# q's products by quarters of the rows, and modulation rows combined by transposes

## Chip, cores and metric

One core of one Trainium2 chip runs the whole kernel. The metric is the device time of one execution in microseconds (us), as the median of several runs. A difference of about 0.2% is what a measurement of this kernel can tell from none.

## What is computed

One step of a two-layer network on 256 tokens (128 of a prompt, 128 of a sample) with a model width of 2048. Only the part that the change touches is shown: the modulation vectors, the first normalisation and the three projections of layer 0.

```python
def ada_mod(cond, w, b):                       # w: (2048, 6 * 2048), one per layer
    m = jax.nn.silu(cond) @ w + b
    return jnp.split(m[:, None, :], 6, axis=-1)  # shift, scale, gate, twice
def rms_norm(x, g):
    xf = x.astype(jnp.float32)
    y = xf * lax.rsqrt(jnp.mean(xf * xf, axis=-1, keepdims=True) + NORM_EPS)
    return (y * g.astype(jnp.float32)).astype(x.dtype)
def modulate(h, shift, scale):
    return h * (1 + scale) + shift
...
    x = x + gate * f(modulate(rms_norm(x, g), shift, scale))   # f: attention, SSD mixer or MLP
    qkv = (h @ w_qkv).reshape(b, L, 3, NA_HEADS, NA_HEAD_DIM)  # the first thing attention does
```

The last two code lines are a summary of the reference's sub-layer. There are two condition vectors, one for the prompt and one for the sample.

## The kernel before

**Weights arrive in chunks.** All weights, 628 chunks in a fixed order, pass through a ring of four buffers `raw`. One chunk is 512 rows by 512 columns (1 MB, as four blocks of 128 rows, `kt`). SyncE (SP in the profile) issues one transfer per chunk (line 378) and waits ahead of it until the chunk four places earlier has left its buffer. Chunks are of two types.

- A weight chunk (type `L`) is split into two parts. ScalarE (ACT) writes the rounded part `w_hi` (line 505, two instructions of half a chunk), VectorE (DVE) the remainder `w_lo` (line 795, two instructions). Both have two slots, so the split of chunk k waits until TensorE (PE) has read chunk k-2. Its buffer is free once `w_lo` is written. TensorE then runs 64 products over the 256 token columns, held as a high and a low half in `HL` (lines 1202, 1203, 1205; the trace counts them as 32 rows of matmul, since one row can stand for two). Four column blocks of 128 go to banks 0 to 3.
- A modulation chunk (type `M`) is not split. TensorE multiplies it with the condition vectors as it lies (line 1185), into four strips of 32 rows in bank 7 (`MROW`). Its buffer is free once TensorE has read it.

**Groups.** Four chunks of one type give 512 output columns, a group. A group of weights ends with the evacuation of the four banks: ScalarE copies the right half of a bank to `U` (line 549), VectorE adds the left half (line 871), and one VectorE step (`finish`) writes the result where it is needed. A group of modulation chunks ends on three engines: ScalarE copies the strips to `m_rows` (line 535), TensorE combines them with a small selecting matrix `comb` (line 1235, four products), and VectorE adds the bias (line 847). There are 48 modulation groups, 192 chunks.

**Phases.** The first phase (`mod`) has eight modulation groups and nothing else: the shift and scale of the first normalisation. Then come the first normalisation (`norm`, lines 564 to 577 on ScalarE, 893 to 917 on VectorE, 1249 on TensorE) and the phases q, k, v and wo, with four mixed groups each: modulation and weight chunks in turn, M L M L M L M L. Up and down projections of the first MLP follow by quarters; `up0_0` to `up0_3`, `down0_0` and `down0_1` are mixed, so 40 groups are mixed in all. `down0_2` and `down0_3` and everything of layer 1 have weight chunks alone.

**Order within a mixed group.** It is written out by hand and is the same on every engine in each group. ScalarE splits the group's weight chunks, then the first weight chunk of the next group, then copies the strips to `m_rows`, then evacuates the four banks. TensorE runs the last weight chunk in block order (all of bank 0, then bank 1, 2, 3), then combines the strips, then starts on the next group. TensorE's combining waits for `m_rows_in`, the semaphore of ScalarE's copy.

Of the kernel before, what the change touches and what calls it, by code (L numbers as in the profile page):

```python
# [29 lines left out]
P = 128  # L30
# [23 lines left out]
PAT = {  # L54
    "M": [("M", q) for q in range(4)],
    "L": [("L", q) for q in range(4)],
    "LM": [(t, q) for q in range(4) for t in ("M", "L")],
    "L8": [("L", q) for q in range(8)],
}
# [20 lines left out]
class Phase:  # L80


    def __init__(self, name, kind, pat, n, w=None, k0=0, c0=0, mod=None, operand=None, width=CH_N, **more):
        self.name, self.kind, self.pat, self.n = name, kind, pat, n
        self.w, self.k0, self.c0, self.mod, self.operand, self.width = w, k0, c0, mod, operand, width
        self.more = more
        self.chunks = PAT[pat]
        self.m = len(self.chunks)
        self.last_q = max(q for _, q in self.chunks)

    def col0(self, rep):

        return mix_col(*MIX[rep]) if self.kind == "mix" else rep * self.width


def layout(ins):

    (mod_w, w1, w2, wqkv, wo, w_in, w_out) = (ins[k] for k in (
        "mod_w", "mlp_w1", "mlp_w2", "na_wqkv", "na_wo", "ssm_w_in", "ssm_w_out"))
    ph = [Phase("mod", "mod", "M", 8, mod=(0, 0))]  # L100
    for j, kind in enumerate("qkv"):
        ph.append(Phase(kind, kind, "LM", 4, w=wqkv[0], c0=j * D, mod=(0, 8 + 4 * j), operand="HL"))
    ph.append(Phase("wo", "res", "LM", 4, w=wo[0], mod=(0, 20), operand="HID", layer=0, gate=2 * KT))
    for layer in range(2):
        if layer == 1:
            ph.append(Phase("dt", "dt", "L", 1, w=w_in[0], c0=D_INNER + XBC_TILES * P, operand="HL", width=P))
            ph.append(Phase("mix", "mix", "L", len(MIX), w=w_in[0], c0=0, operand="HL"))
            ph.append(Phase("wout", "res", "L8", 4, w=w_out[0], operand="YY", layer=1, gate=2 * KT))
        for quarter in range(N_QUARTERS):
            ph.append(Phase(f"up{layer}_{quarter}", "w1", "L" if layer else "LM", 4, w=w1[layer], c0=quarter * D,  # L110
                            mod=None if layer else (1, 4 * quarter), operand="HL"))
            late = layer == 0 and quarter < 2
            ph.append(Phase(f"down{layer}_{quarter}", "res", "LM" if late else "L", 4, w=w2[layer], k0=quarter * KT,
                            mod=(1, 16 + 4 * quarter) if late else None, operand="HID", layer=layer, gate=5 * KT))
    t = g = mg = 0
    for p in ph:
        p.T0, p.G0, p.M0 = t, g, mg
        t += p.m * p.n
        g += p.n if "L" in p.pat else 0
        mg += p.n if "M" in p.pat else 0  # L120
    return ph


def chunk_source(ins, p, col0, typ, q):

    if typ == "M":
        layer, g0 = p.mod
        view = ins["mod_w"][layer].rearrange("(t p) n -> p t n", p=P)
        return view[:, 4 * q:4 * q + 4, bass.ds(g0 * CH_N + col0, CH_N)]
    view = p.w.rearrange("(t p) n -> p t n", p=P)  # L130
    return view[:, p.k0 + 4 * q:p.k0 + 4 * q + 4, bass.ds(p.c0 + col0, p.width)]


def program(nc, ins, outs):
    ph = layout(ins)
    by_name = {p.name: p for p in ph}
    N_CHUNKS = ph[-1].T0 + ph[-1].m * ph[-1].n
    owner = [p for p in ph for _ in range(p.m * p.n)]
    typ_of = [p.chunks[c % p.m][0] for p in ph for c in range(p.m * p.n)]
    nth = [typ_of[:T].count(typ_of[T]) for T in range(N_CHUNKS)]  # L140
    l_chunks = [T for T in range(N_CHUNKS) if typ_of[T] == "L"]

# [4 lines left out]
    def by_block(p, c):  # L147


        typ, q = p.chunks[c]  # L150
        return typ == "L" and (q == p.last_q or (q == 0 and p.pat != "LM") or p.width < CH_N)

    def read_count(T, u):

        p = owner[T]
        return 4 * nth[T] + 4 if by_block(p, (T - p.T0) % p.m) else 4 * nth[T] + 2 * (u + 1)

    ctx = ExitStack()
    with ctx:
# [48 lines left out]
        comb = sb("comb", [P, 2])  # L208
# [37 lines left out]
        STAT, MCOL, MROW = bank[5], bank[6], bank[7]  # L246
# [17 lines left out]
        rin = sem("rin")  # L264
        xin = sem("xin")
# [32 lines left out]
        G_END = {p.name: p.G0 + p.n for p in ph if "L" in p.pat}  # L298
        block = ctx.enter_context(nc.Block())

        def runs(eng, p, body):

            if p.n <= 2:
                for i in range(p.n):
                    body(i, 0)
                return
            for i in range(p.n):
                body(i, 0)

        def first_splits(p):  # L310


            if p.pat == "LM":
                return {0: ((), (2,)), 1: ((), (3, 4)), 2: ((), (5, 6)), 3: ((), (7,))}
            return {0: ((), ()), 1: ((), ()), 2: ((2,), ()), 3: ((3,), ())}

        after_norm = {1, 5, 13, 16}
        mix, wout = by_name["mix"], by_name["wout"]

        def mix_T(rep, c):  # L320

            return mix.T0 + 4 * rep + c
# [4 lines left out]
        def first_l(p):  # L327
            return [t for t, _ in p.chunks].index("L") if "L" in p.pat else None

        def split_ahead(k, rep):  # L330

            p = ph[k]
            if rep + 1 < p.n:
                return p.T0 + (rep + 1) * p.m + first_l(p) if "L" in p.pat else None
            if k + 1 == len(ph) or (k + 1 in after_norm and first_l(ph[k + 1])):
                return None
            return ph[k + 1].T0 + first_l(ph[k + 1])


        @block.sync  # L340
        def _(sp):
# [22 lines left out]
            for p in ph:  # L364
                def body(rep, shift, p=p):

                    col0 = p.col0(rep)
                    for c, (typ, q) in enumerate(p.chunks):
                        T = p.T0 + rep * p.m + c
                        if T >= RAW_SLOTS:  # L370

                            if typ_of[T - RAW_SLOTS] == "L":
                                sp.wait_ge(lo_ready, 2 * (nth[T - RAW_SLOTS] + 1))
                            else:
                                sp.wait_ge(m_read, nth[T - RAW_SLOTS] + 1)
                        n = p.width if typ == "L" else CH_N
                        dst = raw[:, T % RAW_SLOTS, 0:CH_KT * n].rearrange("p (t n) -> p t n", t=CH_KT)
                        sp.dma_start(dst, chunk_source(ins, p, col0, typ, q)).then_inc(raw_in[T % RAW_SLOTS], 16)
                        h = rep - SCAN0
                        if p.kind == "mix" and h >= 0:  # L380
                            if c == 0 and h % 2:
                                load_ea(h // 2)
                            if c == 1:
                                load_units(h)
                runs(sp, p, body)
# [3 lines left out]
        def _(pool):  # L389

            c = ins["consts"]
            pool.dma_start(ident[:, :], c[:, 0, :]).then_inc(cin, 16)
            pool.dma_start(comb[:, :], c[:, 5, 0:2]).then_inc(cin, 16)
# [1133 lines left out]
```

## Time and profile before

| | us |
|---|---|
| median of three runs | 3014.55 (3012.49 to 3018.74) |
| the profiled execution | 3016.7 |
| its span, first to last instruction | 3014.9 |
| TensorE busy | 2895.7 (96%) |
| VectorE busy | 1723.4 (57%) |
| ScalarE busy | 1335.8 (44%) |
| TensorE's mean granted clock | 0.977 of full |
| bytes moved by DMA | 697.71 MB, mean 231 GB/s |

TensorE is busy nearly all the time from the first product of q on. Ahead of that lies the opening of about 130 us, in which it has little to do: modulation chunks arrive and are used one by one. A busy share says when an engine had an instruction in it, not that the instruction ran at full rate; the granted clock beside it says which of the two clock levels it ran at.

### The profile page before, as it was taken

The numbers are of one execution on the slowest core, as the hardware profiler recorded it, in microseconds if no ns is written. First come the engines' busy times: TensorE is split into PE (matmuls) and PEld (weight loads), VectorE is DVE, ScalarE is ACT, GpSimd is POOL, SyncE is SP. The second block draws the span as 40 slices with busy tenths as digits, with TensorE's granted clock in tenths as the row PEclk, the third lists the DMA queues.
The fourth block names the chain that finished last, engine by engine and source line by source line (L and its number), as shares of the span: only waits on it lengthen the run. The fifth ranks groups of instructions, "written<-read, shape, count | busy, mean of one in ns | idle before, by whom it ended". The sixth has DMA issues, their size and how long they took to land. (4 is left out here: it accounts for less than half of the span.)

```text
span 3014.9 us, 41445 instructions
## 1 busy us (share of the span) xinstructions
PE 2895.7 (96%) x17295; PEld 2360.0 (78%) x17295; DVE 1723.4 (57%) x2471; ACT 1335.8 (44%) x1929; POOL 77.2 (3%) x94
## 2 busy tenths in 40 slices
PE   5799998989999999999979999999999999999997
PEld 2477777767777777877868888888877888888886
DVE  1344345465444554655577777877556666666665
ACT  0233335343333333433446777777443444444443
POOL 2000000000000000000000001121000000000000
PEclk7799999999999999999989999999999999999999
DMA  9888883868888888578447767674554565565652
GB/s 340 294 291 300 305 305 131 303 239 296 299 300 305 304 300 302 199 266 286 140 153 224 227 215 228 209 231 168 190 173 140 185 193 193 180 199 182 188 190 83
DMA packets 378570, 697.71 MB, mean 231 GB/s; under 512 B 12192, under 2 KB 55392, under 8 KB 377360
## 3 DMA queue, kind: packets, MB, share of 16 engines
q1 hardware_dynamic: 373568, 676.38, 65.8%
q0 software_dynamic: 4816, 18.69, 1.8%
q8 instruction: 137, 2.24, 0.3%
q14 instruction: 49, 0.40, 0.0%
HBM read 686.50 MB, written 8.52 MB: 231 GB/s over the span
## 5 line engine op out<-in xcount | busy, mean ns | idle before, releaser
L795 DVE TENSOR_TENSOR w_lo<-raw,w_hi 128x1024 fp32r<-128x1024 f32 x872 | 1037.1, 1220 | 954.9 <-ACT w_hi L505 954.2
L1203 PE MATMUL bank<-HL,w_hi 128*128 128x512 f32 x4368 | 1424.8, 401 | 48.9 <-DVE HL L899 44.6
L505 ACT ACTIVATE w_hi<-raw 128x1024 fp32r<-128x1024 f32 x872 | 884.2, 1048 | 1187.5 <-PE bank L1203 552.9
L1203 PE MATMUL bank<-HID,w_hi 128*128 128x512 f32 x2560 | 819.1, 397 | 0.0
L1203 PEld LDWEIGHTS bank<-HL,w_hi 128*128 128x128 f32 x4368 | 682.7, 190 | 150.1 <-issue 98.8
L1202 PE MATMUL bank<-HL,w_lo 128*128 128x256 f32 x2184 | 610.9, 280 | 0.0
L1205 PE MATMUL bank<-HL,w_lo 128*128 128x256 f32 x2184 | 609.3, 279 | 0.0
L1202 PEld LDWEIGHTS bank<-HL,w_lo 128*128 128x128 f32 x2184 | 412.8, 189 | 100.5
L1205 PEld LDWEIGHTS bank<-HL,w_lo 128*128 128x128 f32 x2184 | 413.9, 190 | 87.7
L1203 PEld LDWEIGHTS bank<-HID,w_hi 128*128 128x128 f32 x2560 | 394.4, 189 | 40.8 <-issue 39.4
L1202 PE MATMUL bank<-HID,w_lo 128*128 128x256 f32 x1280 | 356.5, 278 | 0.0
L1205 PE MATMUL bank<-HID,w_lo 128*128 128x256 f32 x1280 | 355.3, 278 | 0.0
L1202 PEld LDWEIGHTS bank<-HID,w_lo 128*128 128x128 f32 x1280 | 240.3, 188 | 58.4
L1205 PEld LDWEIGHTS bank<-HID,w_lo 128*128 128x128 f32 x1280 | 240.7, 188 | 52.8
L871 DVE TENSOR_TENSOR U<-bank,U 128x256 f32<-128x256 f32 x417 | 164.2, 420 | 164.7 <-ACT U L549 164.5
L549 ACT ACTIVATE U<-bank 128x256 f32<-128x256 f32 x417 | 150.7, 383 | 236.8 <-PE bank L1203 220.7
L1185 PE MATMUL bank<-raw,cond_w 128*32 128x512 f32 x1536 | 220.9, 652 | 18.2 <-DMA raw<-in_mod_w 17.5
L1185 PEld LDWEIGHTS bank<-raw,cond_w 128*32 128x32 f32 x1536 | 31.9, 111 | 83.0 <-DMA raw<-in_mod_w 47.3
L837 DVE SCALAR_TENSOR_TENSOR X<-U,modv,X 128x128 f32<-128x128 f32 x320 | 87.6, 347 | 0.8
L535 ACT ACTIVATE m_rows<-bank 128x512 f32<-128x512 f32 x48 | 27.9, 582 | 92.9 <-PE bank L1185 92.9
L1235 PEld LDWEIGHTS bank<-comb,m_rows 128*128 128x128 f32 x384 | 52.8, 202 | 18.1 <-ACT m_rows L535 16.3
L1235 PE MATMUL bank<-comb,m_rows 128*128 128x2 f32 x384 | 49.7, 251 | 5.7 <-ACT m_rows L535 5.7
(201 smaller groups left out, 1253.2 us busy)
## 6 DMA issues: line engine op xcount, KB each, us to landing
raw<-in_mlp_w SPq DMA_DIRECT2D x256, 1024.0 KB, 5.5
raw<-in_mod_w SPq DMA_DIRECT2D x192, 1024.0 KB, 5.1
raw<-in_ssm_w_in SPq DMA_DIRECT2D x80, 1024.0 KB, 5.2
raw<-in_na_wqkv SPq DMA_DIRECT2D x48, 1024.0 KB, 7.2
raw<-in_ssm_w_out SPq DMA_DIRECT2D x32, 1024.0 KB, 5.0
raw<-in_na_wo SPq DMA_DIRECT2D x16, 1024.0 KB, 7.5
bc_prompt<-ac_scratch SPq DMA_DIRECT2D x16, 512.0 KB, 8.5
bc_sample<-ac_scratch SPq DMA_DIRECT2D x16, 512.0 KB, 8.4
```

What stands on the lines that cost most here:

```text
L505: nc.scalar.activation(w_hi[:, k % 2, u * n:(u + 1) * n], raw[:, T % RAW_SLOTS, u * n:(u + 1) * n], ACT.Copy).then_inc(hi_ready, 1)
L535: nc.scalar.activation(m_rows[:, :], MROW[:, :], ACT.Copy).then_inc(m_rows_in, 1)
L549: i = nc.scalar.activation(U[:, b, :], bank[b][:, TOK:2 * TOK], ACT.Copy)
L795: nc.vector.tensor_tensor(w_lo[:, k % 2, s], raw[:, T % RAW_SLOTS, s], w_hi[:, k % 2, s], ALU.subtract).then_inc(lo_ready, 1)
L837: i = nc.vector.scalar_tensor_tensor(xt, U[:, b, r * SEQ:(r + 1) * SEQ], gt, xt, ALU.mult, ALU.add)
L871: i = nc.vector.tensor_tensor(U[:, b, :], bank[b][:, 0:TOK], U[:, b, :], ALU.add)
L1185: i = nc.tensor.matmul(MROW[32 * kt:32 * kt + 32, :], cond_w[:, at:at + 32], raw[:, T % RAW_SLOTS, kt * CH_N:(kt + 1) * CH_N], start=q == ...
L1202: nc.tensor.matmul(bank[b][:, 0:TOK], lo, a[:, 0:TOK], start=False, stop=False)
L1203: i = nc.tensor.matmul(bank[b][:, :], hi, a, start=first, stop=last)
L1205: i = nc.tensor.matmul(bank[b][:, 0:TOK], lo, a[:, 0:TOK], start=False, stop=False)
L1235: i = nc.tensor.matmul(MCOL[:, 2 * b:2 * b + 2], m_rows[:, b * P:(b + 1) * P], comb[:, :], start=True, stop=True)
```

## The change

The phase `mod` shrinks from eight groups to two, which give shift and scale for the first quarter (512) of the 2048 rows. The other six are spread over q: q is worked off by quarters of the contracted rows. For each quarter there are four weight chunks, one per 512 output columns, each a group of its own with its own evacuation, and the result is added up in `qT` on VectorE. Among the weight chunks of quarter k stand the eight modulation chunks that quarter k+1 needs, as M M M L, M M M L, M M L, L. The last quarter has its four weight chunks alone. The first normalisation is done by quarters, too, with ScalarE applying scale and shift (`first_operand`).

Since q now takes six modulation groups instead of four, and the opening two instead of eight, four groups are left over. They go to `down0_2`, which becomes mixed. The number of mixed groups in k, v, wo and the MLP is 40 now; it was 36 there, with 4 more in q.

The modulation strips alternate between banks 7 and 4. They are combined by four transposes with the identity, and VectorE sums the strips. The combining no longer stands behind the group. In a mixed group it stands in the middle of the last weight chunk, behind bank 1; in q it stands behind the second modulation chunk of the next group, or behind bank 1 of a weight chunk, whichever comes first. The first weight chunk of the MLP is now split ahead, as in other phases.

The loads of the condition vectors, the identity and the tokens move from GpSimd's queue (POOL) to ScalarE's. The attention tables are loaded during q and prepared on VectorE during k.

The core of the diff (on ScalarE, then VectorE, then TensorE):

```diff
+    ph = [Phase("mod", "mod", [pat("MMMM")] * 2)]
+    quarters = [pat(m + "L", k) for k in range(4) for m in (("MMM", "MMM", "MM", "") if k < 3 else ("",) * 4)]
+    ph.append(Phase("q", "q", quarters, w=wqkv[0], c0=0, operand="HL"))
...
+            ph.append(Phase(f"down{layer}_{quarter}", "res", [mixed if layer == 0 and quarter < 3 else plain] * 4,
...
-        STAT, MCOL, MROW = bank[5], bank[6], bank[7]
+        STAT, MCOL, MROW = bank[5], bank[6], (bank[7], bank[4])
...
+            q_phase = ph[1]
+            for rep in range(16):
+                k, g = rep // 4, rep % 4
+                split(split_ahead(1, rep))
+                for mg in rows_done(q_phase, rep):
+                    copy_rows(mg)
+                if g == 3 and k < 3:
+                    first_operand(k + 1)
+                gi = q_phase.G0 + rep
+                for b in range(4):
+                    act.wait_ge(w_read, 4 * nth[l_T(q_phase, rep, 0)] + b + 1)
+                    if gi:
+                        act.wait_ge(group_out, gi)
+                    nc.scalar.activation(U[:, b, :], bank[b][:, TOK:2 * TOK], ACT.Copy).then_inc(evac, 1)
...
+                        if rep < 4:
+                            i = nc.vector.tensor_scalar(qT[:, tiles, :], Uall, float(P) ** -0.5, None, ALU.mult)
+                        else:
+                            i = nc.vector.scalar_tensor_tensor(qT[:, tiles, :], Uall, float(P) ** -0.5, qT[:, tiles, :],
+                                                               ALU.mult, ALU.add)
...
+                                if b == 1:
+                                    combine()
...
-                    if "M" in p.pat:
-
-                        pe.wait_ge(m_rows_in, p.M0 + 1 + s)
-                        pe.wait_ge(mod_out, p.M0 + 1 + s)
-                        for b in range(4):
-                            i = nc.tensor.matmul(MCOL[:, 2 * b:2 * b + 2], m_rows[:, b * P:(b + 1) * P], comb[:, :],
-                                                 start=True, stop=True)
-                        i.then_inc(m_cols, 1)
...
+                i.then_inc(m_read, 1)
+                if m % 4 == 1:
+                    combine()
+                read[0] = m + 1
+
+            def combine():
+
+                if combined[0] == read[0] // 4:
+                    return
+                mg = combined[0]
+                combined[0] += 1
+                pe.wait_ge(m_rows_in, mg + 1)
+                pe.wait_ge(mod_out, mg + 1)
+                for b in range(4):
+                    i = nc.tensor.transpose(MCOL[:, b * P:(b + 1) * P], m_rows[:, b * P:(b + 1) * P], ident[:, :])
+                i.then_inc(m_cols, 1)
```

**TensorE at the end of a mixed group, before.** A row is an instruction with its line, result, operands and the semaphores that it waits for. `w_hi` and `w_lo` rows are products of a weight chunk, `raw,cond_w` of a modulation chunk, `comb,m_rows` the combining.

```order
L1205 MATMUL bank<-HL,w_lo 128x256
L1202 MATMUL bank<-HL,w_lo 128x256
L1203 MATMUL bank<-HL,w_hi 128x512
L1235 MATMUL bank<-comb,m_rows 128x2 [waits mod_out,m_rows_in]
L1235 MATMUL bank<-comb,m_rows 128x2 x3
L1185 MATMUL bank<-raw,cond_w 32x512 [waits m_rows_in,raw_in0]
```

TensorE after the change, at the middle of the last weight chunk of a mixed group of k:

```order
L1265 MATMUL bank<-HL,w_hi 128x512 x2
L1267 MATMUL bank<-HL,w_lo 128x256
L1264 MATMUL bank<-HL,w_lo 128x256
L1265 MATMUL bank<-HL,w_hi 128x512
L1325 MATMUL bank<-ident,m_rows 128x128 [waits mod_out,m_rows_in]
L1325 MATMUL bank<-ident,m_rows 128x128 x3
L1265 MATMUL bank<-HL,w_hi 128x512
```

The combining moved from behind the chunk's last product to behind its second column block, two blocks earlier, with the same wait.

**TensorE in the first quarter of q, after**, from the end of the quarter's first weight chunk to the start of its second:

```order
L1265 MATMUL bank<-HL,w_hi 128x512
L1308 MATMUL bank<-raw,cond_w 32x512 [waits raw_in0]
L1308 MATMUL bank<-raw,cond_w 32x512 x3
L1308 MATMUL bank<-raw,cond_w 32x512 [waits m_rows_in,raw_in1]
L1308 MATMUL bank<-raw,cond_w 32x512 x3
L1308 MATMUL bank<-raw,cond_w 32x512 [waits raw_in2]
L1308 MATMUL bank<-raw,cond_w 32x512 x3
L1325 MATMUL bank<-ident,m_rows 128x128 [waits mod_out,m_rows_in]
L1325 MATMUL bank<-ident,m_rows 128x128 x3
L1265 MATMUL bank<-HL,w_hi 128x512 [waits lo_ready,bank_free,oper]
```

The combining of a group stands between the third modulation chunk and the weight chunk behind it, so that weight chunk queues behind the wait for `m_rows_in`.

**ScalarE in the same place of q, after**: the evacuation of the first weight chunk (`U`), the split of the third (`w_hi`), the copy of the strips (`m_rows`), the evacuation of the second, and the split of the fourth.

```order
L620 ACTIVATE U<-bank 128x256 [waits w_read] x4
L501 ACTIVATE w_hi<-raw 128x1024 [waits w_read,raw_in2]
L501 ACTIVATE w_hi<-raw 128x1024 [waits w_read]
L547 ACTIVATE m_rows<-bank 128x512 [waits m_cols,m_read]
L620 ACTIVATE U<-bank 128x256 [waits group_out,w_read] x4
L501 ACTIVATE w_hi<-raw 128x1024 [waits w_read,raw_in3]
```

In before's q, the same stretch of ScalarE has four splits to each copy and evacuation:

```order
L505 ACTIVATE w_hi<-raw 128x1024 [waits w_read,raw_in3]
L505 ACTIVATE w_hi<-raw 128x1024 [waits w_read]
L505 ACTIVATE w_hi<-raw 128x1024 [waits w_read,raw_in1]
L505 ACTIVATE w_hi<-raw 128x1024 [waits w_read]
L535 ACTIVATE m_rows<-bank 128x512 [waits m_cols,m_read]
L549 ACTIVATE U<-bank 128x256 [waits group_out,w_read] x4
```

The copy still stands behind the split of the next group's weight chunk; in q a group now is a single weight chunk, and the chunk split ahead is the one behind two more modulation chunks.

## Rows read from the trace of the kernel before

**Rows 1.** Busy by stretch: PE, PEld, DVE, ACT, POOL; granted clock, DMA share, GB/s.
```profile
80.00:100.00 20.00, 15.00 (x80) 4.42 (x80) 0.24 (x2) 1.19 (x2) 0.00 (x0) 0.62 1.05 387
...
1208.08:1297.44 89.36, 89.36 (x514) 77.78 (x513) 54.19 (x76) 38.17 (x47) 0.00 (x0) 1.00 0.57 191
```
**Rows 2.** Timeline of TensorE at the opening's end: start, us, engine, line, operation, count, idle before.
```profile
105.18 1.93 PE L1185 MATMUL bank<-raw,cond_w 128*32 128x512 f32 x8 [0.78 <-DMA raw<-in_mod_w]
107.89 1.93 PE L1185 MATMUL bank<-raw,cond_w 128*32 128x512 f32 x8 [0.77 <-DMA raw<-in_mod_w]
...
112.27 8.83 PE L1249 MATMUL bank<-SQ,one 128*128 128x256 f32 x32
...
129.28 0.79 PE L1203 MATMUL bank<-HL,w_hi 128*128 128x512 f32 x1 [6.55 <-DVE HL L899]
...
136.62 1.07 PE L1185 MATMUL bank<-raw,cond_w 128*32 128x512 f32 x8
137.62 0.50 PE L1203 MATMUL bank<-HL,w_hi 128*128 128x512 f32 x1
```
**Rows 3.** Timeline of TensorE at ends of mixed groups.
```profile
241.85 0.95 PE L1235 MATMUL bank<-comb,m_rows 128*128 128x2 f32 x8
242.72 0.64 PE L1185 MATMUL bank<-raw,cond_w 128*32 128x512 f32 x4
...
263.05 1.06 PE L1185 MATMUL bank<-raw,cond_w 128*32 128x512 f32 x8
269.73 0.95 PE L1235 MATMUL bank<-comb,m_rows 128*128 128x2 f32 x8
...
297.61 0.95 PE L1235 MATMUL bank<-comb,m_rows 128*128 128x2 f32 x8
...
1408.18 0.95 PE L1235 MATMUL bank<-comb,m_rows 128*128 128x2 f32 x8
```
**Rows 4.** Timeline of ScalarE at the same ends.
```profile
265.05 2.01 ACT L505 ACTIVATE w_hi<-raw 128x1024 fp32r<-128x1024 f32 x2 [4.76 <-DMA raw<-in_na_wqkv]
266.96 0.58 ACT L535 ACTIVATE m_rows<-bank 128x512 f32<-128x512 f32 x1
...
294.10 2.01 ACT L505 ACTIVATE w_hi<-raw 128x1024 fp32r<-128x1024 f32 x2 [6.01 <-DMA raw<-in_na_wqkv]
296.01 0.58 ACT L535 ACTIVATE m_rows<-bank 128x512 f32<-128x512 f32 x1
...
1402.73 0.58 ACT L535 ACTIVATE m_rows<-bank 128x512 f32<-128x512 f32 x1
```
**Rows 5.** Two transfers issued one after the other at 122.79: KB, us to landing.
```profile
raw<-in_mod_w SPq DMA_DIRECT2D x1, 1024.0 KB, 4.9
raw<-in_na_wqkv SPq DMA_DIRECT2D x1, 1024.0 KB, 7.2
```
**Rows 6.** Groups of instructions on the page: out<-in, count, busy us, mean ns.
```profile
L795 DVE TENSOR_TENSOR w_lo<-raw,w_hi 128x1024 fp32r<-128x1024 f32 x872 | 1037.1, 1220 | 954.9 <-ACT w_hi L505 954.2
L871 DVE TENSOR_TENSOR U<-bank,U 128x256 f32<-128x256 f32 x417 | 164.2, 420 | 164.7 <-ACT U L549 164.5
L549 ACT ACTIVATE U<-bank 128x256 f32<-128x256 f32 x417 | 150.7, 383 | 236.8 <-PE bank L1203 220.7
```
**Rows 7.** Timeline of VectorE and ScalarE: first normalisation, and eight scale-and-bias steps later.
```profile
121.64 1.75 DVE L893 RECIPROCAL rbc<-rbc 128x256 f32<-128x256 f32 x1 [3.97 <-ACT rbc L564]
126.91 1.06 ACT L577 ACTIVATE HL<-SQ 128x1024 fp32r<-128x1024 f32 x1 [5.30 <-DVE SQ L917]
1629.97 2.44 ACT L670 ACTIVATE bc_prompt<-bc_prompt,ac_tok 128x128 f32<-128x128 f32 x8
```
**Rows 8.** Timeline of TensorE: four transposes in the SSD scan, and what follows.
```profile
1660.13 0.60 PE L1395 MATMUL bank<-ident,ROOM 128*128 128x128 f32 x4
1660.57 0.39 PE L1396 MATMUL bank<-ROOM 128*128 128x128 f32 x2
```
**Rows 9.** The transposes' line by itself: durations in ns (min/median/max), first and last start.
```profile
L1395 PE MATMUL bank<-ident,ROOM x64: 270/272/273, 1633.2 to 2043.2; 128*128 128x128 f32 x64
```

More of the change, by code:

```diff
@@ L52, with pat @@
 N_QUARTERS = DFF // D
[L54 to L59, printed above, removed]
+MODS = ([(0, g) for k in range(4) for g in (k, 4 + k)] + [(0, g) for g in range(8, 24)] + [(1, g) for g in range(24)])
+def pat(s, k=0):
+    chunks = []
+    for typ in s:
+        chunks.append((typ, k))
+        k += typ == "L"
+    return chunks
 MIX = [("B", 0), ("C", 0), ("x", 0), ("x", 1), ("x", 2), ("B", 1), ("x", 3), ("C", 1), ("x", 4), ("z", 0),
@@ L362, in load_ea @@
                         sp.dma_start(ea[64 * e:64 * e + 64, d, :, :], src).then_inc(ea_in, 16)
[L364 to L385, printed above, removed]
+            for T in range(N_CHUNKS):
+                p, rep, c = where[T]
+                typ, q = p.groups[rep][c]
+                if T >= RAW_SLOTS:
+                    if typ_of[T - RAW_SLOTS] == "L":
+                        sp.wait_ge(lo_ready, 2 * (nth[T - RAW_SLOTS] + 1))
+                    else:
+                        sp.wait_ge(m_read, nth[T - RAW_SLOTS] + 1)
+                n = p.width if typ == "L" else CH_N
+                dst = raw[:, T % RAW_SLOTS, 0:CH_KT * n].rearrange("p (t n) -> p t n", t=CH_KT)
+                sp.dma_start(dst, chunk_source(ins, p, rep, typ, q, nth[T])).then_inc(raw_in[T % RAW_SLOTS], 16)
+                h = rep - SCAN0
+                if p.kind == "mix" and h >= 0:
+                    if c == 0 and h % 2:
+                        load_ea(h // 2)
+                    if c == 1:
+                        load_units(h)
         @block.gpsimd
@@ L851, in body @@
[L851 to L859 removed]
+                for rep in range(p.n):
+                    ls = p.l_at(rep)
+                    for j in range(1, len(ls)):
+                        if j == (1 if len(ls) < len(p.groups[rep]) else 2) and rep:
+                            if p.kind != "mix":
+                                finish(rep - 1)
+                            for mg in rows_done(p, rep - 1):
+                                mod_bias(mg)
+                        if rep or k not in after_norm:
+                            split(l_T(p, rep, j))
@@ new lines, in _, with beside_q @@
+            mod_bias(0)
+            dve.wait_ge(rms_root, 1)
+            link(nc.vector.reciprocal(rbc[:, :], rbc[:, :]))
+            times_root(0)
+            mod_bias(1)
+            scale_ready(0)
+            first_low(0)
+            split(l_T(ph[1], 0, 0))
+            def beside_q(rep, c):
+                k, g = rep // 4, rep % 4
+                for mg in rows_done(ph[1], rep):
+                    mod_bias(mg)
+                    if mg % 2:
+                        scale_ready(k + 1)
+                if k < 3 and g == 0:
+                    times_root(k + 1)
+                if k < 3 and g == 3:
+                    first_low(k + 1)
@@ L1251, in norm @@
                 norms[0] += 1
-            pe.wait_ge(cin, 32)
-            pe.wait_ge(rin, 16 * 14)
-            for s in range(4):
+            pe.wait_ge(cond_rows, 64)
+            nc.tensor.transpose(bank[0][:, 0:P], rows[:, 0, :], ident[:, :]).then_inc(par_t, 1)
+            pe.wait_ge(init, 1)
+            pe.wait_ge(cond_in, 1)
+            for T in range(4):
+                strips(T)
+            pe.wait_ge(rin, 16 * 11)
+            for s in range(1, 4):
                 i = nc.tensor.transpose(bank[0][:, s * P:(s + 1) * P], rows[:, s, :], ident[:, :])
```

417 lines of the change are left out of this document (211 added, 206 removed).

## Prediction

> **What bounds the kernel now.** I read the busy time by stretches first, since the 96% of TensorE is a mean over unlike parts. In 80 to 100 us TensorE has work in 15 of 20 us at a granted clock of 0.62 while the transfers run at 387 GB/s; in 1208 to 1297 us it is busy all the time at full clock and the transfers have room (57%) [rows 1]. So the opening hangs on transfers and everything behind it on TensorE. The timeline of TensorE gives the opening's shape: modulation chunks follow each other at 107.89 - 105.18 = 2.71 us, and the first product of q starts at 129.28 [rows 2]. The ends of the mixed groups give the pace behind it: 297.61 - 269.73 = 27.88 us per group [rows 3]. A modulation chunk takes 137.62 - 136.62 = 1.00 us of it [rows 2], the combining 242.72 - 241.85 = 0.87, and from the last modulation chunk to the combining are 269.73 - 263.05 = 6.68 [rows 3], so the last weight chunk has 5.68. The other three have (27.88 - 4.00 - 0.87 - 5.68) / 3 = 5.78. The k phase starts at 242.72 [rows 3]: that is the mark against which the new q is measured.
>
> The change takes 24 modulation chunks out of an opening where TensorE is half idle. It pays with a wait in a new place: TensorE's combining now stands ahead of work that is ready. What comes ahead of that wait decides the result, so I follow it first.
>
> **Term 1, the mixed groups of k, v, wo and the MLP.** Removed per group: the combining behind the group, 0.87, less 0.10 that the last weight chunk gains (5.78 instead of 5.68): 0.77. Added: four transposes. Four such take 0.60 in the SSD scan, but the next instruction starts 1660.57 - 1660.13 = 0.44 after them [rows 8], so 0.44. Without a wait the change would save 0.33 per group.
>
> But the transposes stand behind block 1 of the last chunk and need ScalarE's copy. In the group that ends at 269.73 (the first of k), the last chunk starts at 263.05 + 1.00 = 264.05 and is through two of its four blocks 2.84 later, at 266.89. ScalarE starts the copy at 266.96 and ends it at 267.54 [rows 4]: TensorE would stand for 0.65. The copy is late because the split ahead of it waits for its transfer (4.76 us idle at 265.05 [rows 4]). That transfer is issued when a buffer comes free, in step with TensorE, so a standing TensorE doesn't make it earlier. In the group ending at 297.61 the copy ends at 296.59, where two blocks are through at 294.77: 1.82. In the last mixed group (1408.18) it ends 2.03 ahead: no wait [rows 3, 4]. Over the 36 groups from k on that are mixed before, this difference is zero in 4, 0.5 to 1.0 in 19, and 1.1 to 2.8 in 13; the mean is 1.02. Before, 2.84 us more of products covered it.
>
> Per group: -0.77 + 0.44 + 1.02 = +0.69; times 36: **+25 us**. Bounds: -0.33 each if no wait shows (-12), +1.3 each if every copy were as late as the slow ones (+47).
>
> The Trainium skill ("TensorE: Matmul & The Clock Gate", Part 4: PE-mode transpose) prices one 128x128 transpose inside a kernel at about 275 ns. By that price four would be an estimate of 1.1 us, and 36 groups some 24 us dearer than by my 0.44. The trace agrees on the length of one, 0.272 us [rows 9], and shows that four follow each other faster than that, 0.60 in all [rows 8]; I go by the rows.
>
> **Term 2, the four groups moved into `down0_2`.** Now sixteen weight chunks take 89.36 us there at full clock [rows 1]. As four mixed groups they take 4 x (27.88 + 0.69) = 114.3: **+25 us**. Bounds: +21 without the wait, +28.
>
> **Term 3, the opening.** First product of q, now at 129.28. The new one: eight modulation chunks and two token tiles of the same size, ten transfers at 2.71, the first landing 4.9 after its issue [rows 2, 5]: about 30 us. TensorE is through with the eighth at 32; the norm's products take up to 8.83 more [rows 2]: 41. Then a chain: square root 0.5 (an estimate by the evacuation of the same size, 0.38 [rows 6]), reciprocal 1.75 [rows 7], the multiply by the root 1.22 (the size of [rows 6], first row), scale and shift of the quarter 0.6 (an estimate, half of that multiply for three small steps), eight scale-and-bias steps on ScalarE 2.4, the high half 1.06 [rows 7], the low half 1.22, and half a weight chunk's remainder 1.22 [rows 6]. Together 10: **first product at 51**. The first chunk after such a pause runs partly at the lower clock level: 136.62 - 129.28 = 7.34 instead of 5.78 [rows 2]. So its end is at 58.3.
>
> **Term 4, a quarter of q.** Let t be the end of the fourth modulation chunk of a quarter, the first in the second M M M L.
> - Reading it frees the buffer for the seventh modulation chunk; the eighth and the third weight chunk go out as chunks five and six are read, at t+1 and t+2. Landing: t+4.9 [rows 5], then 2.7 for each that follows [rows 2]: the third weight chunk at t+10.3.
> - ScalarE splits it (266.96 - 265.05 = 1.9), then copies the strips (0.58) [rows 4]: t+12.8. Until then TensorE stands at the transposes, behind which the second weight chunk queues, ready or not. It had done its three modulation chunks at t+2.0, so **10.8 us of idle**.
> - Transposes 0.44, second weight chunk 7.34 (lower clock again), two modulation chunks 2.0, third weight chunk with transposes 6.2 (their copy is in time, since ScalarE needs only a chunk that landed long ago), fourth 5.78: t+34.6.
> - Meanwhile four loads for the next quarter go out from t+21.6: the fourth of them, a weight chunk, lands at t+21.6 + 4.9 + 3 x 2.7 = t+34.6. ScalarE splits it (1.9), does eight scale-and-bias steps (2.44) and the high half (1.06) [rows 7]: t+40.0. VectorE's low half (1.22), then the first bank's addition (0.42) [rows 6], since the evacuation stands behind all that on ScalarE: t+41.8. TensorE has used the three modulation chunks by t+37.6: **another 4.2 us of idle**.
> - First weight chunk 5.78, first of the next three modulation chunks 1.0: the period is **48.6 us**, with 31.8 us of TensorE's work in it (8 x 1.0 + 4 x 5.78 + 2 x 0.44).
>
> The first t is 58.3 + 1.0 = 59.3, the third 156.5. The last quarter has no modulation chunks, and its first weight chunk lands early: it starts at t+36.5. Its four groups are bound by the chain of split, `finish` and evacuation: VectorE 2 x 1.22 + 1.22 + 4 x 0.42 = 5.3 in series with an evacuation of 0.38 [rows 6] and semaphores, about 6.1 each; end at t+36.5 + 24.2 = 217. Late loads, as in the slow third of the groups above, about 1.2 each in three or four places of the chain: +4. k starts at **221** instead of 242.7: **-22 us**. Bounds: -35 (no lower clock, TensorE done earlier with the norm) and -8 (lower clock behind both pauses of each quarter).
>
> **Term 5, the rest.** The first MLP weight chunk is split ahead in wo's last group, ahead of the squares of the next norm, and a later split now stands ahead of a low half on VectorE: +2 (one split of 1.9 [rows 4], bounds 0 and +4). VectorE's two passes over the attention table in k, the qT additions and the sum of strips lie on an engine that has half its time free (54 of 89 us busy [rows 1]): nothing. GpSimd's late loads share the transfers with the third quarter: 1 us, inside the bounds.
>
> Sum: +25 + 25 - 22 + 2 = **+30 us** on the profiled execution of 3016.7 (span 3014.9). The same difference on the median 3014.55 gives 3044.
>
> **Rivals.**
> 1. *The copies are in time* (not slower). If the group's next weight chunk lands 1 us earlier or more, the wait at the transposes is gone. Then term 1 is -12, term 2 +21: 3014.55 - 12 + 21 - 22 + 2 = **3004**. Against it: 32 of 36 groups have the copy late, and the transfer follows TensorE. For it: the loads are also re-timed by the change. Chance 0.12.
> 2. *q runs at the pace of its transfers.* Twelve chunks at 2.71 are 32.5 us, 16 less than my 48.6; three quarters give -48: **2996**. It needs the first pause (10.8) to be absent, so the wait order on ScalarE not to be what I read. Chance 0.07.
> 3. *The clock falls more often in q.* The opening shows 0.62 at 75% busy [rows 1]. If the modulation chunks and the first weight chunk behind the second pause also run at the lower level, 3 x 1.0 + 1.6 per quarter: +14, **3058**. Chance 0.13.
> 4. *Transposes without overlap.* One transpose by itself lasts 0.272 us [rows 9]; if four behind a wait don't overlap, they take 1.09 instead of 0.44, and 40 groups give +26: **3070**. Against it: four overlap in the scan [rows 8]. The price of the Trainium skill's page named above is this one. Chance 0.05.
>
> **How the numbers follow.** My forecast has 0.60, its own range 3026 to 3060; 0.03 is left for what I don't see. The 8-in-10 range takes in rival 3 above and reaches down to rival 1: 3003 to 3066; rival 2 and the upper end of rival 4 are left out. A measurement here tells 0.2%, 6 us, from no change. Slower: 0.60 + 0.13 + 0.05, less 0.03 for the forecast's lower edge and plus 0.01: 0.76. Faster: rivals 1 and 2 and 0.01: 0.20. Same: 0.04.
>
> **What would show it.** Right: in the profile of after, the first product of q stands near 51 us; TensorE shows three waits of about 11 us for `m_rows`, each at the third modulation chunk of the second M M M L, and three shorter ones for the operand; k starts near 221; a mixed group takes 28.6 us and the transposes show a wait for `m_rows` of 1 us in most groups; `down0_2` takes 114. Wrong: no wait at the transposes in the mixed groups (rival 1), a quarter of q near 33 us (rival 2), a clock well under 0.9 through q (rival 3), transposes over 0.8 us a group (rival 4).

## The result and the profile after

The changed kernel takes 3071.93 us (median of four runs, 3063.16 to 3076.78) against 3016.17 of the kernel before (now four runs): ratio 1.018, 95% interval 1.0168 to 1.0193. It is slower by 56 us, where +30 was forecast; 3071.93 lies above the range (3003 to 3066). The profiled execution has a span of 3069.2 against 3014.9 before: +54.3. Two runs at a lower clock throughout are left out of all figures: one of `e4_tables_late` (5753.94 us, granted clock 0.51) and one of the kernel before (4108.70, 0.65).

To find where these 54 us lie, take the last of VectorE's additions of each weight group (line 899, before line 871) as the group's end, and compare stage by stage:

| stage | before | after | difference | forecast |
|---|---|---|---|---|
| start to the end of q's last group | 242.89 | 235.86 | -7.0 | -22 |
| k to `up0_2`, 32 mixed groups | 965.42 | 999.53 | +34.1 | with `up0_3` and term 5: +27 |
| `down0_2`, four groups | 90.08 | 113.14 | +23.1 | +25 |
| `up0_3`, four mixed groups | 110.83 | 115.40 | +4.6 | (above) |
| `down0_3` to the end | 1605.7 | 1605.3 | -0.4 | 0 |

The first view is TensorE's waits: who is waited for, us in total, times, longest. In the kernel before, the combining's wait is

```profile
PE bank L1235 <- ACT m_rows L535: 5.7, 8, 0.7
```

and in the changed one the same wait, now of the transposes, heads the list:

```profile
PE bank L1325 <- ACT m_rows L547: 71.7, 41, 11.4
PE bank L1265 <- DVE HL L937: 41.1, 9, 8.9
PE bank L1265 <- DVE U L899: 12.0, 2, 6.3
```

The first line holds three waits of 11.3 us in q (34.0 together) and 37.7 us in the mixed groups: 0.94 for each of the 40. Two of the 40 have none; 27 have 0.4 to 1.2, eleven 1.5 to 2.2. One of the eleven, TensorE's timeline:

```profile
1198.64 0.40 PE L1265 MATMUL bank<-HL,w_hi 128*128 128x512 f32 x1
1201.00 1.10 PE L1325 MATMUL bank<-ident,m_rows 128*128 128x128 f32 x4 [1.96 <-ACT m_rows L547]
1201.75 0.78 PE L1265 MATMUL bank<-HL,w_hi 128*128 128x512 f32 x1
1202.33 0.41 PE L1267 MATMUL bank<-HL,w_lo 128*128 128x256 f32 x1
...
1204.82 0.28 PE L1264 MATMUL bank<-HL,w_lo 128*128 128x256 f32 x1
```

Behind the pause the same product takes 0.78 instead of 0.40 for about three microseconds. TensorE runs at the lower of its two clock levels, 1.2 instead of 2.4 GHz; the granted clock of this stretch is 0.50 (columns as in [rows 1]):

```profile
1201.75:1204.25 2.50, 2.50 (x10) 2.21 (x9) 0.82 (x3) 0.00 (x0) 0.00 (x0) 0.50 0.55 209
```

This happened behind five of the eleven longer pauses (at 432.64, 633.10, 910.37, 1201.00 and 1373.84) and behind none of the shorter ones; each time the transposes and the second half of the weight chunk together took about 1.5 us more than behind the others, where the half takes 2.97. ScalarE at that place:

```profile
1198.46 2.00 ACT L501 ACTIVATE w_hi<-raw 128x1024 fp32r<-128x1024 f32 x2 [5.96 <-DMA raw<-in_mlp_w]
1200.37 0.58 ACT L547 ACTIVATE m_rows<-bank 128x512 f32<-128x512 f32 x1
```

It had waited 5.96 us for a transfer, splits it, and only then copies: the order that was read for [rows 4]. In q the same thing is larger. TensorE and ScalarE in the first quarter:

```profile
61.02 2.78 PE L1308 MATMUL bank<-raw,cond_w 128*32 128x512 f32 x24
75.13 1.11 PE L1325 MATMUL bank<-ident,m_rows 128*128 128x128 f32 x4 [11.33 <-ACT m_rows L547]
```

```profile
72.59 2.00 ACT L501 ACTIVATE w_hi<-raw 128x1024 fp32r<-128x1024 f32 x2 [10.10 <-DMA raw<-in_na_wqkv]
74.50 0.58 ACT L547 ACTIVATE m_rows<-bank 128x512 f32<-128x512 f32 x1
```

And the stretches of the same place (columns as in [rows 1]):

```profile
61.00:75.00 14.00, 2.80 (x25) 0.68 (x24) 5.63 (x9) 3.90 (x8) 0.00 (x0) 0.74 0.83 300
75.00:87.00 12.00, 11.87 (x66) 9.04 (x67) 6.48 (x11) 3.99 (x8) 0.00 (x0) 0.87 0.17 49
```

While TensorE stands, the transfers run (83%, 300 GB/s); once it works, they stop (17%). Around the long pause of each of the first three quarters they take turns instead of overlapping. SyncE's issues show why the transfers stop:

```profile
62.14 1.23 SPq L381 DMA_DIRECT2D raw<-in_mod_w  x2
63.86 0.92 SPq L381 DMA_DIRECT2D raw<-in_na_wqkv  x2
83.78 1.78 SPq L381 DMA_DIRECT2D raw<-in_mod_w  x3
```

The buffers are filled in turn, and the next one holds a modulation chunk that TensorE reads only at 82.65, behind the weight chunk that waited with the transposes. For 19 us nothing is issued. Over the whole of q the granted clock is 0.82, and k starts at 234.74:

```profile
53.30:234.74 181.44, 129.45 (x705) 96.88 (x705) 85.39 (x130) 66.94 (x128) 5.97 (x9) 0.82 0.65 222
```

```profile
234.74 1.06 PE L1308 MATMUL bank<-raw,cond_w 128*32 128x512 f32 x8
```

### The profile page after: what moved, and what is told of

Read it like the earlier page. It is cut to its first block and busy times, and to the rows that moved or that the text cites. A ratio compares the mean times of both kernels' runs of the same rounds, so it can differ in the third digit from the quotient of the medians.

```text
span 3069.2 us, 41270 instructions
## 1 busy us (share of the span) xinstructions
PE 2886.5 (94%) x17103; PEld 2343.5 (76%) x17103; DVE 1755.6 (57%) x2551; ACT 1360.1 (44%) x2009; POOL 73.8 (2%) x87
## 5 line engine op out<-in xcount | busy, mean ns | idle before, releaser
L1265 PE MATMUL bank<-HL,w_hi 128*128 128x512 f32 x4368 | 1442.7, 405 | 65.5 <-DVE HL L937 41.1
L1265 PE MATMUL bank<-HID,w_hi 128*128 128x512 f32 x2560 | 828.3, 399 | 0.1
L1265 PEld LDWEIGHTS bank<-HL,w_hi 128*128 128x128 f32 x4368 | 691.6, 192 | 158.5 <-issue 94.9
L1264 PEld LDWEIGHTS bank<-HL,w_lo 128*128 128x128 f32 x2184 | 417.0, 191 | 102.1
L1267 PEld LDWEIGHTS bank<-HL,w_lo 128*128 128x128 f32 x2184 | 418.5, 192 | 88.2
L899 DVE TENSOR_TENSOR U<-bank,U 128x256 f32<-128x256 f32 x465 | 184.9, 419 | 228.0 <-ACT U L539 202.7
L539 ACT ACTIVATE U<-bank 128x256 f32<-128x256 f32 x401 | 145.2, 382 | 286.3 <-PE bank L1265 270.0
L1308 PE MATMUL bank<-raw,cond_w 128*32 128x512 f32 x1536 | 206.1, 615 | 7.8 <-DMA raw<-in_mod_w 7.1
L1325 PE MATMUL bank<-ident,m_rows 128*128 128x128 f32 x192 | 33.1, 298 | 71.7 <-ACT m_rows L547 71.7
L1325 PEld LDWEIGHTS bank<-ident,m_rows 128*128 128x128 f32 x192 | 21.6, 146 | 89.3 <-ACT m_rows L547 87.3
L620 ACT ACTIVATE U<-bank 128x256 f32<-128x256 f32 x64 | 21.3, 384 | 53.2 <-PE bank L1265 31.1
```

The costliest lines, as they stand in the source:

```text
L539: i = nc.scalar.activation(U[:, b, :], bank[b][:, TOK:2 * TOK], ACT.Copy)
L620: nc.scalar.activation(U[:, b, :], bank[b][:, TOK:2 * TOK], ACT.Copy).then_inc(evac, 1)
L899: i = nc.vector.tensor_tensor(U[:, b, :], bank[b][:, 0:TOK], U[:, b, :], ALU.add)
L1264: nc.tensor.matmul(bank[b][:, 0:TOK], lo, a[:, 0:TOK], start=False, stop=False)
L1265: i = nc.tensor.matmul(bank[b][:, :], hi, a, start=first, stop=last)
L1267: i = nc.tensor.matmul(bank[b][:, 0:TOK], lo, a[:, 0:TOK], start=False, stop=False)
```

## Experiment 1: the copy ahead of the split

The theory: both kinds of pause are a matter of order on ScalarE, whose copy needs nothing of the transfer that it queues behind. Its rival: the transfers set the pace, and the wait would show up elsewhere. `e1_copy_mixed` has the first half of this edit, `e2_copy_q` the second, `e3_copy_both` both.

```diff
@@ ScalarE, phase(): the mixed groups
                     nxt = split_ahead(k, rep)
+                    for mg in rows_done(p, rep):
+                        copy_rows(mg)
                     if nxt is not None:
                         split(nxt)
...
-                    for mg in rows_done(p, rep):
-                        copy_rows(mg)
@@ ScalarE, q
+                for mg in rows_done(q_phase, rep):
+                    copy_rows(mg)
                 split(split_ahead(1, rep))
-                for mg in rows_done(q_phase, rep):
-                    copy_rows(mg)
```

> The changed kernel, but in the mixed groups of k, v, wo and the MLP ScalarE copies the finished modulation rows ahead of the next weight chunk's split instead of behind it; q is left as it is. Theory A (the pause before the transposes is the order on ScalarE: the copy stands behind a split that waits for its transfer): the 0.94 us of pause per group go, and with them the drops to the lower clock behind the longer ones. A group without pause is 27.88 - 0.87 (combining) - 5.68 + (2.84 + 0.36 + 2.97) = 27.5 us, so 40 groups save about 1.1 to 1.3 us each: 3072 - 48 = 3024, between 3016 and 3030. Theory B (the pause is the pace of the transfers, the copy's place only shows it): the same time is then lost at the next first product, which waits for its low half: 3055 to 3072.

Measured: 3021.97 (3019.92 to 3023.76), 50 us less than the changed kernel; against the kernel before 1.002 (1.001 to 1.003). Theory A. In TensorE's timeline the transposes now follow the products without a gap:

```profile
312.98 0.40 PE L1265 MATMUL bank<-HL,w_hi 128*128 128x512 f32 x1
313.21 0.60 PE L1325 MATMUL bank<-ident,m_rows 128*128 128x128 f32 x4
313.56 0.48 PE L1265 MATMUL bank<-HL,w_hi 128*128 128x512 f32 x1
...
340.74 0.60 PE L1325 MATMUL bank<-ident,m_rows 128*128 128x128 f32 x4
```

and most groups last 27.53 (340.74 - 313.21), where 27.5 was worked out.

> The changed kernel, but in q alone ScalarE copies the modulation rows ahead of the split of the next weight chunk; the mixed groups are left as they are. Theory A (the three pauses of 11.3 us in q are a copy queued behind a split for a transfer that is not needed yet): a quarter is then bound by its loads and the operand chain, about 38 to 40 us instead of 52 to 53, so k starts near 195 to 200 instead of 234.7 and the time is 3072 - 37 = 3035, between 3027 and 3045. Theory B (q is held by its transfers and the operand chain, and the pause only moves to the first product of the next quarter): k starts at 225 or later and the time stays above 3060.

Measured: 3052.85 (3051.91 to 3053.57): 19 us less, between the two theories, so neither as stated. k starts at 215.1 instead of 234.7. Only the first of the three pauses is gone; the other two are still there with up to 8.1 us, because the copy now stands behind the evacuation of the group ahead, and that one behind the split of its own next chunk. ScalarE in the second quarter:

```profile
107.26 2.00 ACT L501 ACTIVATE w_hi<-raw 128x1024 fp32r<-128x1024 f32 x2 [12.19 <-DMA raw<-in_na_wqkv]
111.41 1.21 ACT L620 ACTIVATE U<-bank 128x256 f32<-128x256 f32 x4 [2.14 <-DVE qT L848]
112.48 0.63 ACT L547 ACTIVATE m_rows<-bank 128x512 f32<-128x512 f32 x1
```

> Both edits: the copy ahead of the split in q and in the mixed groups. Theory A: the two savings add, 3072 - 48 - 37 = 2987, between 2975 and 3003, which is under the kernel before. Theory B: above 3050.

Measured: 3000.65 (2999.18 to 3002.70), 0.9945 of the kernel before (0.993 to 0.996). The two savings add: 50 + 19 = 69, measured 71. The wait is down to what q keeps:

```profile
PE bank L1325 <- ACT m_rows L547: 15.6, 2, 8.1
```

## Experiment 2: the transposes alone

`e8_before_transposes` is the kernel before with one part of the change: transposes at the old place, behind the group.

```diff
                         for b in range(4):
-                            i = nc.tensor.matmul(MCOL[:, 2 * b:2 * b + 2], m_rows[:, b * P:(b + 1) * P], comb[:, :],
-                                                 start=True, stop=True)
+                            i = nc.tensor.transpose(MCOL[:, b * P:(b + 1) * P], m_rows[:, b * P:(b + 1) * P], ident[:, :])
```

VectorE sums the four strips ahead of the bias, as in the changed kernel.

> The kernel before with one part of the change alone: the modulation rows are combined by four transposes instead of four matmuls against the selection matrix, at the old place behind the group; VectorE's sum of strips comes with it. Theory A (the four transposes hold TensorE 0.41 us, the old combining 0.87): 40 mixed groups of q to the MLP, 0.46 each, give 18 us: 2998, between 2994 and 3003. Rival (at that place, with the pipeline empty behind them, four transposes take their single length of 0.27 each, 1.1 in all): 3016 + 9 = 3025.

Measured: 3000.01 (2995.80 to 3001.65), ratio 0.9947 (0.9931 to 0.9963): theory A. At the end of a group four transposes take 183.05 - 182.52 = 0.53 to the next instruction:

```profile
182.52 0.60 PE L1236 MATMUL bank<-ident,m_rows 128*128 128x128 f32 x4
183.05 0.64 PE L1186 MATMUL bank<-raw,cond_w 128*32 128x512 f32 x4
...
210.05 0.60 PE L1236 MATMUL bank<-ident,m_rows 128*128 128x128 f32 x4
```

The group lasts 27.53 here too (210.05 - 182.52), exactly as with the transposes in mid-chunk and no pause. So the move to block 1 brought nothing of its own: behind the group the copy had 2.84 us more cover.

## Experiment 3: what holds q

First the late loads of GpSimd. `e4_tables_late` is the changed kernel with them one quarter later:

```diff
-            pool.wait_ge(w_read, l_done(by_name["q"].t0[8]))
+            pool.wait_ge(w_read, l_done(by_name["q"].t0[12]))
```

> The changed kernel, but GpSimd's loads of the attention tables start when the last quarter of q starts, not at its third. Theory A (these loads push the third quarter's chunks: the fourth of them took 20.6 us from issue to landing instead of 11): the modulation chunks at 166.1 take 2.8 us again instead of 7.1 and the pause behind them starts and ends earlier, 9 us saved, 3063, between 3058 and 3068. Rival (the third quarter is held by something else, or the last quarter, which has fewer chunks to load, gives the same time back): 3069 to 3075.

Measured: 3068.94 (three runs, 3063.17 to 3069.95), against 3071.93 (3063.16 to 3076.78): the two can't be told apart, and the time lies between the two expectations. In the trace the third quarter's modulation chunks do take 2.78 instead of 7.11, but the pause behind them stays:

```profile
166.46 2.78 PE L1308 MATMUL bank<-raw,cond_w 128*32 128x512 f32 x24
180.72 1.12 PE L1325 MATMUL bank<-ident,m_rows 128*128 128x128 f32 x4 [11.48 <-ACT m_rows L547]
```

k starts at 230.9 instead of 234.7: 4 us, not 9.

Then the rest of q, on top of `e3_copy_both`. `e5_operand_first`: in the last group of a quarter, ScalarE and VectorE make the next operand and free the banks ahead of the next split. `e6_rows_later`: the first combining of a quarter moves behind block 1 of the next weight chunk. `e7_all`: both, with the tables late.

```diff
@@ e5, ScalarE (VectorE likewise)
-                split(split_ahead(1, rep))
-                if g == 3 and k < 3:
+                early = g == 3 and k < 3
+                if early:
                     first_operand(k + 1)
+                else:
+                    split(split_ahead(1, rep))
...  (evacuation)
+                if early:
+                    split(split_ahead(1, rep))
@@ e6, TensorE
-                if m % 4 == 1:
+                if m % 4 == 1 and m < 12:
                     combine()
```

> The kernel with the copy ahead of the split everywhere (3000.65 us), and in q, in the last of each quarter's four groups, ScalarE makes the next quarter's operand and evacuates the banks before it splits the next weight chunk, and VectorE its low halves and additions likewise. Theory A (the second pause of a quarter, 5.6 us at 137.5 to 143.1 and some 2.6 before the last quarter, is operand and bank queued behind that split, which waits for its transfer): both go, and 2993, between 2988 and 2998. Theory B (the quarter is paced by the four buffers, which the modulation chunks hold until TensorE reads them; what one wait gives, the next transfer takes): 2998 to 3004.

Measured: 3001.03 (2998.26 to 3004.10).

> The kernel with the copy ahead of the split everywhere, and the first combining of each quarter of q stands at block 1 of the weight chunk behind the modulation chunks, as the second one does. Theory A (the weight chunk of the second group is ready before the copy: landed at 106.5, low half near 109.7, first product at 113.2): 3.5 us less in the second and third quarter, 2994, between 2990 and 2998. Theory B (paced by the buffers): 2998 to 3004.

Measured: 3000.71 (2998.32 to 3003.09).

> All of these together: copy ahead of the split everywhere, operand ahead of the split, combining later in q, and GpSimd's table loads at the last quarter. Theory A: 3001 - 7 - 7 - 2 = 2985, between 2978 and 2993. Theory B: 2994 to 3004.

Measured: 2993.17 (2989.63 to 2994.53); 0.9925 of before (0.9909 to 0.9940).

Alone, the two edits are worth nothing, as theory B has it: each takes its wait away, and the next wait takes the gain. In `e5_operand_first` the first product of the third quarter comes at 138.41 instead of 143.10, and then the modulation chunks wait 8.34 us for a transfer issued beside GpSimd's loads (with those loads late, in `e7_all`, the wait there is 2.18):

```profile
138.41 0.47 PE L1272 MATMUL bank<-HL,w_hi 128*128 128x512 f32 x1
...
154.50 1.93 PE L1315 MATMUL bank<-raw,cond_w 128*32 128x512 f32 x8 [8.34 <-DMA raw<-in_mod_w]
```

All three together, `e7_all` gains 7.5 us of the 16 that were added up, which is at the edge of both theories.

Now the buffers by themselves. In the changed kernel modulation chunks for the next quarter land early and are read late, so they sit in the four buffers and nothing can be issued. Three more buffers up to the end of q, in the room of `HID`, which is not in use by then:

```diff
+    in_q = ph[2].T0
+    for T in range(N_CHUNKS):
+        i = T % (RAW_SLOTS + 3) if T < in_q else min(range(RAW_SLOTS), key=lambda j: owner_of[j])
...
+        spare = sb("spare", [P, 3, CH_KT * CH_N], offset=at_HID)
```

`f1_after_7` is this in the changed kernel, `f2_all_7` in `e7_all`, `f3_before_7` in the kernel before, `f4_before_transposes_7` in the one of experiment 2.

> The changed kernel with seven buffers for raw chunks instead of four up to the end of q (three more in the room of HID, which is not yet in use); from k on four as before. Nothing else. Theory B (a quarter of q is paced by the four buffers: modulation chunks sit in them until TensorE reads them, and the transfers stop meanwhile, 11 us at a time): chunks arrive three earlier, so the copies are no longer behind a split that waits, the three pauses of 11 us go, k starts near 195 instead of 234.7, and the time is 3072 - 37 = 3035, between 3022 and 3045. Theory A (the order on ScalarE and VectorE holds q, not the buffers): k starts at 225 or later, 3060 to 3072.

Measured: 3041.09 (3032.23 to 3046.68): 31 us less, theory B. In the trace, which is of the fastest run, k starts at 200.3. The first product of q comes no earlier than before (52.65 against 53.30), so the gain lies in q: there TensorE is idle for 26 us instead of 52 and busy for 121 instead of 129, at a granted clock of 0.90 instead of 0.82. The three pauses have not all gone: they are 2.10, 5.71 and 15.65 us, the last in the quarter with the table loads:

```profile
151.12 1.12 PE L1341 MATMUL bank<-ident,m_rows 128*128 128x128 f32 x4 [15.65 <-ACT m_rows L563]
```

> The kernel with copy and operand ahead of the splits, combining later and late table loads (2993 us), with the same seven buffers. Theory B: TensorE's own work from 53 on is 24 x 0.93 + 16 x 5.78 + 6 x 0.4 = 117 us, some 15 us of waiting for the operand stay, and k starts near 185 instead of 207.7: 2972, between 2965 and 2980. Theory A (buffers are not the cause any more): 2988 to 2996.

Measured: 2966.39 (2964.75 to 2969.30), 0.9833 of the kernel before (0.9819 to 0.9848): theory B, and the fastest of all. k starts at 177.86:

```profile
177.86 1.07 PE L1331 MATMUL bank<-raw,cond_w 128*32 128x512 f32 x8
```

In the stretches that took turns above, work and transfers now overlap, at full clock. Over the whole of q the clock is 0.97, and TensorE is busy for 118.46 of 124.54 us:

```profile
61.00:75.00 14.00, 14.00 (x95) 8.99 (x94) 6.55 (x12) 6.90 (x11) 0.00 (x0) 1.00 0.86 305
75.00:87.00 12.00, 11.83 (x78) 8.48 (x77) 8.40 (x17) 8.55 (x19) 0.00 (x0) 1.00 1.00 358
```

```profile
53.46:178.00 124.54, 118.46 (x708) 87.83 (x712) 84.85 (x131) 66.71 (x129) 5.97 (x9) 0.97 0.88 312
```

> Control: the kernel before with the same seven buffers up to the end of q. Its opening is held by the pace of the transfers themselves (a chunk each 2.71 us) and its q by TensorE, so more buffers bring nothing: 3016, between 3011 and 3019. If four buffers hold any opening, also that of before, it gets faster by more than 6: under 3010.

Measured: 3011.71 (3008.55 to 3014.99), ratio 0.9985 (0.9976 to 0.9995). Some 5 us, so the buffers are hardly what held the kernel before. What they gain lies in its opening: the first product of q comes at 122.46 instead of 129.28 [rows 2], and from there to k it takes 113.5 us as it did (113.4):

```profile
122.46 0.79 PE L1219 MATMUL bank<-HL,w_hi 128*128 128x512 f32 x1 [6.55 <-DVE HL L915]
```

> The kernel before with the four transposes at the old place (3000 us) and with seven buffers up to the end of q: the two gains that need no new order of q. If they add, 3000 - 5 = 2995, between 2990 and 2999. Against 2966 of the new order with its waits mended and the same buffers, that would put the new order of q itself at some 28 us of gain. If the new order is worth nothing and the buffers did all of it, this kernel comes near 2966 as well: under 2975.

Measured: 2996.97 (2993.63 to 2999.97), which fits two gains that add; but the 3 us against `e8_before_transposes` lie within the spread of the runs, so this is not shown. That the buffers did all of it is ruled out. With the same buffers and the same transposes, the rest of the change, its waits mended, is worth 2996.97 - 2966.39 = 31 us. In the two profiled executions q's last group ends 57.3 us earlier, `down0_2` takes 20.3 more, and 8.8 are lost in other places.

## Why the prediction was right in sign and wrong in size

The sign came from the right reasons: TensorE does wait at the transposes in nearly every mixed group and three times in q, and `down0_2` costs what was said. Two steps failed: the pauses in the mixed groups (term 1, 14 us dearer than forecast) and the period of a quarter of q (term 4, 14 us dearer). The other terms came out 4 us cheaper, which gives +54 for +30. Step by step:

**Term 1, forecast +25, measured +38.7** (34.1 + 4.6). The parts of its sum hold. Combining by transposes without a wait was put at -0.33 a group; the groups of experiments 1 and 2 give 27.53 against 27.88 [rows 3]: -0.35. The wait was put at 1.02; in the 36 groups of this term it is 0.99. What failed is that a pause was priced at its length alone: what else it costs was put at nothing. Without a pause the transposes start 0.16 before the last product's end and take 0.35; behind one they start after it and take 0.41: 0.22 more, in 34 groups. And behind five pauses the clock fell, 1.5 each. The sum: 36 x (-0.35 + 0.99) + 34 x 0.22 + 5 x 1.5 = 38.0 of the 38.7; the rest is not traced. I had the fall of the clock as a rival (3), but only for q. Experiment 1 gives the price of the pauses in all 40 groups as a whole: 50 us.

The price of four transposes, 0.44 in [rows 8]: 0.35 in mid-chunk, 0.41 behind a pause, 0.53 at a group's end, 0.77 at the lower clock level. The Trainium skill's 275 ns for one ("TensorE: Matmul & The Clock Gate", Part 4: PE-mode transpose; measured there on bf16) agrees with the length of one, 272 ns here on fp32, but four cost 0.35 to 0.53 at full clock, not 1.1. Rival 4 falls, and experiment 2 shows it as well.

**Term 2, forecast +25, measured +23.1.** Right: the waits there are 0.46 to 0.64, shorter than the mean that was used.

**Term 3.** First product of q at 51 forecast, 53.30 measured; the chunk behind it 7.34 forecast, 7.71 measured.

**Term 4, forecast -22, measured -8.0** at the start of k (234.74 for 242.72). The mechanism stands: three waits for `m_rows` of 11.3 (10.8 forecast), each where it was said, and three shorter ones, two for a bank of the first product and one of 2.60 for the operand, before the last quarter. The period was mis-sized:
- the second pause is 6.33 and 5.71, not 4.2, and ScalarE's eight scale-and-bias steps 3.18, not 2.44;
- the weight chunk behind it runs partly at the lower clock level, 7.28 and 8.32 instead of 5.78. That is half of rival 3's case, to which I gave 0.13: the three modulation chunks behind it ran at full rate (2.78 at 112.71). The sign that I had named for it, a clock well under 0.9 through q, did show (0.82).

```profile
105.43 0.77 PE L1265 MATMUL bank<-HL,w_hi 128*128 128x512 f32 x1 [6.33 <-DVE U L899]
...
112.71 2.78 PE L1308 MATMUL bank<-raw,cond_w 128*32 128x512 f32 x24
...
209.90 0.47 PE L1265 MATMUL bank<-HL,w_hi 128*128 128x512 f32 x1 [2.60 <-DVE HL L993]
```

So the periods are 51.7 and 53.4 instead of 48.6. In the third quarter, from the mark t of the prediction (167.2) to the last quarter's first product (209.9) takes 42.7 instead of 36.5. Some 4 of these 6 are GpSimd's loads, by what k's start gains in the one trace of `e4_tables_late`; I had put them at 1. The account of k's start: +2.8 (start of the first quarter), +3.1, +4.8, +6.2, less 3.4 for the last quarter (24.8 for 28.2) is 13.5 of the 13.7. Three of the term's own sums are off by 0.2 us (t+41.8 where its parts give 41.6, 31.8 for 32.0, 24.2 for four times 6.1); nothing hangs on that.

A question that was not asked stands behind these sizes: why the transfers stop. I followed the buffers in the first pause (its 10.8 comes from them) and didn't see that four buffers with chunks that are loaded early and read late make TensorE and the transfers alternate around each long pause. `f1_after_7` and `f2_all_7` show it: 31 and 27 us for three buffers, in a kernel that is otherwise the same. The buffers are not the only cause: the order on ScalarE alone, with four buffers, was worth 19 (`e2_copy_q`).

**Term 5**, +2: not to be seen. The group that follows the norm of the MLP is 0.4 longer.

**Rivals 1 and 2** (copies in time; q at the pace of its transfers) did not happen here, but both could be had: the first by the order of two lines (50 us), and most of the second by all the edits of `f2_all_7` together. There k starts at 177.86, where rival 2 comes to 173 (221 - 48); but TensorE is busy for 95% of q and the transfers for 88%, so that the transfers alone set the pace is not shown. What stood against both rivals was thus an order and a size that the change left as they were.

## To carry to other kernels

The engines here worked off their instructions in the order written, so whatever is ready should stand ahead of whatever waits for a transfer; when a consumer is moved earlier, move its producer too. Chunks that are loaded well ahead of their use need buffers for the whole distance, or the transfers stop while they lie there. And a pause in a stream of products costs more than its length: count the lost overlap (0.22 us here), and the lower clock where it falls (1.5).

## What the runs showed of the hardware

A pause of 1.9 us in TensorE's stream may or may not bring the lower clock: at 1171.27, behind 1.93 us, the next 16 rows took 2.98, at 1201.00, behind 1.96, they took 4.21. Nothing in the rows at hand tells the two apart; the cause is open.
